# First norm with four tile buffers, and another order of prefix tiles in the recurrence's first step

### What does this kernel compute?

```python
def hybrid_layer(x, ...):
    h = rms_norm(x, norm_mix)
    u, q, k, v, g = split(h @ w_in)                  # u: S5 input; the rest: retention
    # S5: lam_bar = exp(lam*dt), b_bar = (lam_bar-1)/lam * b
    #     x_t = lam_bar * x_{t-1} + b_bar u_t  (complex, 64 groups x 64 states)
    #     y = gelu(Re(C x) + d*u); y = y * sigmoid(y @ w_glu + b_glu)
    # retention, chunks of 128 tokens: r_new = r * chunk_decay + (rotary(k) * k_decay)^T v
    x = x + concatenate([s5_out, ret_out]) @ w_out
    h2 = rms_norm(x, norm_ffn)
    gate, up = split(h2 @ w_ffn_in)
    return x + (silu(gate) * up) @ w_ffn_out         # then a last rms_norm
```

### What was edited?

In the first norm the tile buffers `xa` become four for the first eight tiles (two after that), and their loads are issued accordingly. The first tile is scaled within VectorE's coefficient chain, and `coefficients()` runs one tile later. ScalarE's head is split: from tile 3 on the square root stands after the eviction of the tile before. In every third step TensorE turns the tile ahead of its projection.

In the recurrence, prefix tiles 0 and 1 run ahead of `out(0, 0)`; tiles 2, 3 and 4 behind outputs 0, 2 and 4 of step 0; tiles 5 to 11 behind its last output (before, ten tiles lay in this step). `state_in(2, 0, 1)` and `state_in(2, 1, 0)` move behind the last output. The tiles get other slots and waits for their transfers, and the weight halves for the second pair of heads are loaded in the opposite order, with other waits.

```diff
-        xa = [at(base + 86016 + 8192 * i, "xa%d" % i, [128, D]) for i in range(2)]
+        xa = [at(base + o, "xa%d" % i, [128, D]) for i, o in enumerate((86016, 94208, 51200, 59392))]
+        XA = [t % 4 if t < 8 else t % 2 for t in range(NT)]
...
-            (base, base + 4096, base + 8704, base + 12800, mix_base + 23040, base + 43008, base + 47104))]
-        XSLOT = [4 + i % 3 if i < 6 else i % 2 if i < 16 else i % 4 for i in range(32)]
+            (base, base + 4096, base + 8704, base + 12800, mix_base + 32768, mix_base + 18432, base + 43008, base + 47104))]
+        XSLOT = [(5, 4, 6, 7, 4, 0, 1, 4, 0, 1, 4)[i] if i < 11 else (i + 1) % 2 if i < 18 else (i + 3) % 4 for i in range(32)]
+        XLAST = [max([-1] + [j for j in range(i) if XSLOT[j] == XSLOT[i]]) for i in range(32)]
...
-        XFROM = [0, 10, 20, 29, 32]
+        XFROM = [2, 12, 22, 30, 32]
+        BEHIND = [(0, 2, 4), range(6), range(6), (0, 1)]
...
-        W_AT = [2, 4, 6, 8, 10, 12, 14, 16]
+        W_AT = [3, 4, 6, 8, 10, 12, 14, 16]
...
+                sp.dma_start(out=xa[2][:], in_=xs[2]).then_inc(s_xa[2], 16)
...
+                sp.dma_start(out=xa[3][:], in_=xs[3]).then_inc(s_xa[3], 16)
...
-                    if t + 2 < NT:
+                    nxt = [t + 4] if t < 4 else [8, 9][t - 4:t - 3] if t < 6 else [t + 2] if 8 <= t < NT - 2 else []
+                    for u in nxt:
                         sp.wait_ge(n1["hb"], t + 1)
-                        sp.dma_start(out=xa[t % 2][:], in_=xs[t + 2]).then_inc(s_xa[t % 2], 16)
+                        sp.dma_start(out=xa[XA[u]][:], in_=xs[u]).then_inc(s_xa[XA[u]], 16)
...
-                    if n in (1, 2):
-                        sp.wait_ge(s_si, 6 + n)
-                    elif n in (3, 4, 5):
-                        sp.wait_ge(x_p, n - 2)
-                    elif n in (6, 7):
+                    if n == 1:
+                        sp.wait_ge(s_k, 8)
+                    elif n in (2, 3):
+                        sp.wait_ge(s_si, 5 + n)
+                    elif n in (5, 6):
                         sp.wait_ge(s_y, 6)
-                    elif n in (18, 19):
+                    elif n in (19, 20):
                         sp.wait_ge(s_y, 12)
                     elif n:
-                        sp.wait_ge(x_p, n - 1 if n < 18 else n - 3)
+                        sp.wait_ge(x_p, XLAST[n] + 1)
...
                 g.wait_ge(s_u, NU)
-                g.wait_ge(s_k, 8)
...
                 load_half(g, xw[0], s_kvw[1], XPAIR[0], 0, 1)
+                g.wait_ge(s_si, 8)
+                g.wait_ge(x_p, 4)
+                load_half(g, xw[1], s_kvw[0], XPAIR[1], 0, 1)
                 g.wait_ge(s_y, 6)
                 load_half(g, xw[1], s_kvw[0], XPAIR[1], 0, 0)
-                g.wait_ge(x_p, 6)
-                load_half(g, xw[1], s_kvw[0], XPAIR[1], 0, 1)
...
-                    if todo:
-                        project(*todo[0])
+                    if todo and t % 3:
+                        project(*todo.pop(0))
                     if t < NT:
                         turn(t)
-                    for g, ct in todo[1:]:
+                    for g, ct in todo:
                         project(g, ct)
...
                 state_in(1, 0, 0)
+                pre_tile(0)
                 state_in(1, 0, 1)
+                pre_tile(1)
                 state_in(1, 1, 0)
                 for cp in range(4):
                     n = XFROM[cp]
                     for g in range(6):
-                        if g == 4 and cp < 2:
-                            state_in(cp + 2, 0, 1)
-                        if g == 5 and cp < 2:
-                            state_in(cp + 2, 1, 0)
+                        if cp == 1 and g == 4:
+                            state_in(3, 0, 1)
+                        if cp == 1 and g == 5:
+                            state_in(3, 1, 0)
                         out(cp, g)
-                        if n + g < XFROM[cp + 1]:
-                            pre_tile(n + g)
+                        if g in BEHIND[cp]:
+                            pre_tile(n)
+                            n += 1
...
+                    if cp == 0:
+                        state_in(2, 0, 1)
+                        pre_tile(n)
+                        n += 1
+                        state_in(2, 1, 0)
-                    for i in range(n + 6, XFROM[cp + 1]):
+                    for i in range(n, XFROM[cp + 1]):
                         pre_tile(i)
...
# ScalarE, first norm
-                        a.wait_ge(s_xa[t % 2], 16 * (t // 2 + 1))
-                        norm_act_head(a, t, xa[t % 2][:], hb[t % 2][:], n1)
+                        a.wait_ge(s_xa[XA[t]], 16 * XN[t])
+                        norm_act_square(a, t, xa[XA[t]][:], hb[t % 2][:], n1)
+                        if t < 3:
+                            norm_act_sqrt(a, t, n1)
                     if 0 < t <= NT:
                         turned_out(t - 1)
+                    if 3 <= t < NT:
+                        norm_act_sqrt(a, t, n1)
...
# ScalarE, recurrence
+                pre_evict(0)
                 evict(1, 0, 0)
                 evict(1, 0, 1)
+                pre_evict(1)
...
-                        if g == 3 and cp < 2:
-                            evict(cp + 2, 0, 0)
-                            evict(cp + 2, 0, 1)
...
+                    if cp == 0:
+                        evict(2, 0, 0)
+                        evict(2, 0, 1)
...
# VectorE, inside the coefficient chain
+                v.wait_ge(s_gam, 16)
+                norm_dve_scale(v, 0, xa[0][:], hb[0][:], gam[:], n1)
...
-                    if t < NT:
-                        norm_dve_scale(v, t, xa[t % 2][:], hb[t % 2][:], gam[:], n1)
-                    if t == 1:
+                    if 0 < t < NT:
+                        norm_dve_scale(v, t, xa[XA[t]][:], hb[t % 2][:], gam[:], n1)
+                    if t == 2:
                         coefficients()
...
# VectorE, recurrence
+                    if cp == 1:
+                        n -= 2
                     v.wait_ge(s_sev, evicted(cp, 1, 1))
                     turn_in(cp, wzr, n + 2)
+                    if cp == 0:
+                        pre_rotate(1)
...
+                    if cp == 0:
+                        pre_rotate(2)
```

More of the change, by code:

```diff
@@ L149, in build @@
         bst_t = at(base + 67584, "bst_t", [128, 32, 2, 16])
-        xa = [at(base + 86016 + 8192 * i, "xa%d" % i, [128, D]) for i in range(2)]
+        xa = [at(base + o, "xa%d" % i, [128, D]) for i, o in enumerate((86016, 94208, 51200, 59392))]
+        XA = [t % 4 if t < 8 else t % 2 for t in range(NT)]
+        XN = [XA[:t + 1].count(XA[t]) for t in range(NT)]
         hb = [at(mix_base + 4096 * i, "hb%d" % i, [128, D], BF16) for i in range(2)]
@@ L193, in build @@
         xw = [halves("xw%d" % i, *o) for i, o in enumerate((
-            (base + 34816, mix_base + 27648), (base + 67584, base + 43008),
+            (base + 34816, mix_base + 24576), (base + 67584, base + 43008),
             (base + 34816, base + 51200), (base + 67584, base + 43008)))]
@@ L204, in build @@
         s_qgw = [sem("wqg%d_in" % i) for i in range(2)]
-        s_hTx = [sem("hTx%d_in" % i) for i in range(7)]
+        s_hTx = [sem("hTx%d_in" % i) for i in range(8)]
         s_xtab = [sem("xtab%d_in" % i) for i in range(3)]
@@ L221, in build @@
         s_id, s_lam, s_gam, s_misc, s_bc = [sem(x + "_in") for x in ("id", "lam", "gam", "misc", "bc")]
-        s_xa = [sem("xa%d_in" % i) for i in range(2)]
+        s_xa = [sem("xa%d_in" % i) for i in range(4)]
         s_hst = [sem("hT%d_out" % i) for i in range(6)]
@@ L289, in norm_dve_evict, with norm_act_square @@
                           ).then_inc(n["ev0"], 1)
-        def norm_act_head(a, t, x_t, hbt, n):
+        def norm_act_square(a, t, x_t, hbt, n):
             if t >= 2:
@@ L296, in norm_act_head, with norm_act_sqrt @@
             a.activation(out=hbt, in_=x_t, func=AF.Square, accum_out=small[:, 0:1]).then_inc(n["sq"], 1)
+        def norm_act_sqrt(a, t, n):
             a.wait_ge(n["ms"], t + 1)
@@ L512, in pre_tile @@
                     for k in range(16):
-                        ins = pe.matmul(ps[5 + n % 2][:], hTx[XSLOT[n]][:, k, :], xw[pi][k // 8][:, k % 8, :],
+                        ins = pe.matmul(ps[6 - n % 2][:], hTx[XSLOT[n]][:, k, :], xw[pi][k // 8][:, k % 8, :],
                                         start=(k == 0), stop=(k == 15))
@@ L637, in pre_evict @@
                         h = 2 * XPAIR[pi] + x
-                        ins = a.activation(out=xkx[n % 2][:, x * 128:(x + 1) * 128], in_=ps[5 + n % 2][:, x * 128:(x + 1) * 128],
+                        ins = a.activation(out=xkx[n % 2][:, x * 128:(x + 1) * 128], in_=ps[6 - n % 2][:, x * 128:(x + 1) * 128],
                                            func=AF.Copy, scale=xkd[:, t, h:h + 1])
@@ L642, in pre_evict @@
                         a.wait_ge(x_s, n - 1)
```

(26 more changed lines are left out.)

### What did one profiled run look like?

The page is one execution under the profiler, slowest core; times in us unless marked ns, Lnnn a source line. Parts: engine busy times, 40 slices in busy tenths (PEclk is TensorE's granted clock), DMA queues, the critical chain, the costliest instruction groups (busy, mean ns, idle before and its releaser), DMA issues.

```text
span 2009.7 us, 32396 instructions; the slowest of 8 cores (2004.5 to 2009.7 us)
## 1 busy us (share of the span) xinstructions
PE 1839.9 (92%) x12056; PEld 1007.6 (50%) x12056; DVE 846.0 (42%) x1566; ACT 461.5 (23%) x1090; POOL 291.5 (15%) x293
## 2 busy tenths in 40 slices
PE   1999376989999998899999999999999999999997
PEld 1656243445454554445545545554555455546653
DVE  6688885873455555125151122113211311231127
ACT  3654622323344444013100000000000000000024
POOL 3002101000333422010102200210121012101000
PEclk9999588999999999899999999999999999999999
DMA  9752329793745845771749853993598289809604
GB/s 219 218 155 72 68 69 161 163 217 128 96 58 62 108 82 114 184 81 20 103 48 138 116 67 48 135 119 36 83 128 105 21 111 120 105 1 126 63 22 168
DMA packets 308282, 207.88 MB, mean 103 GB/s; under 512 B 203040, under 2 KB 279200, under 8 KB 304416
## 3 DMA queue, kind: packets, MB, share of 16 engines
q0 software_dynamic: 263200, 111.16, 47.3%
q1 hardware_dynamic: 44928, 94.65, 15.5%
HBM read 289.12 MB, written 27.82 MB: 158 GB/s over the span
## 4 chain that ended last, share of the span: by engine, by line
PE 58%; ACT 0%; issue 0%; DVE 0%; DVEq 0%; ACTq 0%
PE ps L1528 34%; PE ps L1552 17%; PE ps L1505 6%; PE ps L270 0%; PE ps L1541 0%; DVE actT L1593 0%; ACT sil L1643 0%; ACT sqs L1649 0%; DVEq L1450 0%; ACT mixT L302 0%; ACT small L1656 0%; DVE small L1616 0%; DVE small L1619 0%; DVEq L1592 0%; ACTq L1642 0%
## 5 line engine op out<-in xcount | busy, mean ns | idle before, releaser
L1528 PE MATMUL ps<-mixT,wgu 128*128 128x384 bf16 x4224 | 689.0, 326 | 1.5 <-ACT mixT L302 1.3
L1528 PEld LDWEIGHTS ps<-mixT,wgu 128*128 128x128 bf16 x4224 | 413.1, 98 | 275.9 <-issue 1.8
L1552 PE MATMUL ps<-w,actT 128*128 128x512 bf16 x1584 | 342.8, 379 | 9.6 <-DVE actT L1593 9.6
L1593 DVE TENSOR_TENSOR actT<-sil,ps 128x384 bf16<-128x384 f32 x132 | 73.1, 554 | 598.3 <-ACT sil L1643 598.3
L1562 DVE TENSOR_TENSOR xn<-xn,ps 128x512 f32<-128x512 f32 x252 | 171.8, 686 | 261.1 <-PE ps L1552 177.1
L1643 ACT ACTIVATE sil<-ps 128x384 f32<-128x384 f32 x132 | 64.8, 491 | 908.3 <-PE ps L1528 908.3
L1552 PEld LDWEIGHTS ps<-w,actT 128*128 128x128 bf16 x1584 | 154.6, 98 | 197.2 <-issue 11.8
L1479 POOL DMA_DIRECT2D wgu<-w_f x88 | 101.0, 1153 | 596.7 <-PE ps L1528 533.2
L417 PE MATMUL ps<-ring,wblk 128*128 128x384 bf16 (+1 forms) x768 | 127.1, 325 | 16.6 <-ACT ring L573 12.6
L1199 PE MATMUL ps<-wqg,hTo 128*128 128x512 bf16 x576 | 137.4, 382 | 0.0
L513 PE MATMUL ps<-xw,hTx 128*128 128x512 bf16 x512 | 121.1, 392 | 17.8 <-DMA xw<-w_in 13.9
(11 more groups left out here) (227 smaller groups left out, 1651.4 us busy)
## 6 DMA issues: line engine op xcount, KB each, us to landing
wgu<-w_f POOLq DMA_DIRECT2D x88, 512.0 KB, 9.7
w<-w_f POOLq DMA_DIRECT2D x11, 2048.0 KB, 17.6
xa<-xs SPq DMA_DIRECT2D x17, 1024.0 KB, 8.2
hTx<-hT_d SPq DMA_DIRECT2D x32, 512.0 KB, 6.8
xw<-w_in POOLq DMA_DIRECT2D x20, 512.0 KB, 11.9
xn<-xs SPq DMA_DIRECT2D x9, 1024.0 KB, 10.6
y<-yo SPq DMA_DIRECT2D x18, 512.0 KB, 2.7
hT_d<-ring SPq DMA_DIRECT2D x17, 512.0 KB, 9.0
```

What stands on the lines that cost most here:

```text
L1528: ins = pe.matmul(ps[pb + x][:, 0:cn], wgu[fc % 3][:, k, x, :], h2T[:, k, c0:c0 + cn], start=(k == 0), stop=(k == 15))
L1552: ins = pe.matmul(ps[4 + cb][:], actT[k][:, ri * 128:(ri + 1) * 128], w2[k // 4][:, k % 4, cb * 512:(cb + 1) * 512], start=(k == 0), stop= ...
L1593: v.tensor_tensor(out=actT[fi][:, c0:c0 + cn], in0=sil[n % 2][:], in1=ps[(n % 2) * 2 + 1][:, 0:cn], op=ALU.mult).then_inc(s_act, 1)
```

### How long did it take before?

| | us |
|---|---|
| median of three runs | 2012.93 |
| the profiled execution, its own time | 2011.26 |
| its span on the slowest core (core 7) | 2009.7 |
| PE busy in the span | 1839.9 (92%) |
| DVE busy in the span | 846.0 (42%) |
| ACT busy in the span | 461.5 (23%) |
| PE busy, 0 to 60 us | 16.5 |
| PE busy, 60 to 200 us | 130.9 |
| PE busy, 200 to 260 us | 20.5 |
| PE busy, 260 to 460 us | 169.0 |

### Faster or slower?

Run time stayed within half a per cent, up by 0.4%.

The kernel became slower: 2021.63 us (median of 11 runs) against 2013.45 us for the kernel before, measured beside it, a ratio of 1.004 (95% interval 1.0027 to 1.0052). The forecast was 1994 us. In some executions the cores of one die run at a lower granted clock and take longer; ratios, and means over the cores, leave those out, while the medians of all runs include them. In the profiled execution the spans of the cores run from 2007.6 to 2016.8 us, before from 2004.5 to 2009.7.

The account below looks back on a forecast made before the run. The prediction took TensorE, running in order, to stand behind transfers and VectorE in both stretches. It took 4 us from the first norm and 15 from the recurrence: 2012.9 - 19 = 1994 us, range 1986 to 2003.

Parts of the forecast that it names:

- The failed step: First norm: earlier tiles share DMA with the fourth weight block, which lands up to 4 us later; nothing won before it.
- The square root behind the eviction: First norm, behind the fourth weight block: ScalarE no longer delays the turned tile's eviction; of 7 us waits, 4 us won.
- Two rotations ahead of the first output: Recurrence: two prefix tiles fill TensorE's idle time; their VectorE rotations, about 1.2 us each, shift the first output 2 to 3 us.
- Weights for tile 8 asked for earlier: Recurrence: tile 8's 13.93 us weight wait shrinks, tile 8 comes near 308 instead of 327 us; 15 us counted.
- The strongest way to the other side: Fourth weight block 8 us late, nearly every prefix tile waits 1 us: 2020 us; slower by over 0.2% given 0.03.

Follow-up runs that it names:

- the first four experiments: Against the kernel before: recurrence part alone, 0.9984; the change with tile loads two ahead, 0.9986, with coefficients turned in step 2, 1.0038, with rotations behind the releasing result, 0.9974.
- the last two: Against the kernel before: the first norm's part alone, 1.0059; the change with tile loads two ahead and rotations behind the releasing result, 0.9954.

### Why was the prediction wrong?

The main cause of the slowdown is the first norm: its part alone makes the kernel 0.59% slower (ratio 1.0059), about 12 us, because tile loads that are issued earlier (the third to the tenth tile four tiles ahead instead of two) take DMA time from the input weights. The recurrence's part alone wins only 0.16%, since 10.9 of the 15.5 us that its steps win are lost ahead of the first output.

1. *The failed step: early tiles share the DMA engines with the weights, but only the fourth block matters, which lands up to 4 us later; the first norm wins 4 us in all.* The fourth block did move by only 6 us (63.0 to 68.7 us after its issue). But the first landed 18 us later (23.6 to 41.9) and the middle ones too (median 42.1 to 60.0). TensorE stood 8.81 us for the second block, at the third projection, and behind that stood the turning of the first coefficients, for which VectorE waited 20.3 us in one piece. VectorE, busy 87.6 of the 100 us from 100 to 200 us before the change, cannot make that up: the first state product came 15.5 us later. With only the tile loads put back to two tiles ahead, the first block landed after 26.5 us, the first state product stood at 212.8 instead of 222.6 us, and the ratio was 0.9986. With the turning of coefficients alone put back, VectorE's long wait vanished, but the first state product came at 226.2 us and the ratio stayed at 1.0038: the weights are the cause, the order only the place.

2. *The square root behind the eviction takes away TensorE's waits for the ring, 7 us in three places, of which 4 us are won.* The waits did vanish from TensorE's list. In their stead it waits for the scaled tile (2.52, 3.06 and 3.65 us in three places), so VectorE set the pace of this stretch, and nothing of the 4 us is seen: from the second turning of coefficients to the first state product it took 133.6 us (88.47 to 222.09) against 131.2 before (77.49 to 208.68). The order of the square root was not tried alone.

3. *Two rotations ahead of the first output cost 2 to 3 us.* Undersized: the stage grew by 9.4 us on average and by 11.6 us on the slowest core. The rotations themselves are 1.2 us each as forecast; left out was that VectorE must first wait for tile 0, and tile 0 for its weights (VectorE's wait 9.35 us, TensorE's 8.31 us). Both weight halves are issued at 240.58 us, behind the fourth state product and 18.5 us behind the first; before, they went out 18.5 and 30.4 us behind it. The change brought only the second half forward, and tile 0 now needs them about 23 us sooner. With the rotations moved behind the result that releases the output, the stage fell to 54.8 us and the ratio to 0.9974. There VectorE's result is no longer what the output waits for: TensorE works without a pause from 277.13 us through tile 1 to the output at 282.30 (slowest core), so the 3 us that are left over the 51.7 of before lie with the two tiles ahead of it.

4. *Weights for tile 8 asked for earlier, tile 8 some 19 us earlier, 15 us won in the steps.* This held in the main: the two weight halves were asked for 17.7 and 27.0 us behind the first output instead of 38.4 and 42.0, the wait of 13.93 us is gone, tile 8 stands 14.9 us nearer to the first output (51.8 instead of 66.7), and the steps took 18.5 us less. A part of these 18.5 us is no gain but a move: two of the 32 tiles, some 3.6 us of TensorE each, now run ahead of the first output. In absolute time tile 8 came at 337.2 and not at 308 us, since the stages ahead of it were late.

5. *The strongest way to the other side: the early tiles hold the fourth weight block back by 8 us, the new slots make nearly every tile wait 1 us, and the kernel takes 2020 us.* It named the right transfers, but held the fourth block to be the harm, and the waits of the tiles for their own transfers came to only 5.4 us in three places. Its 2020 us lay near the result by a partly wrong way.

With both faults mended, tiles loaded two ahead and rotations behind, the same change takes 0.9954 of the time before (2006.25 us). What stays open is the rest of the first norm's loss: with the loads put back the first state product stands at 212.8 us, 5.7 us behind the kernel before on the first chip, but only 2.3 us behind the first norm of before on the same chip (210.5 us). VectorE still waits 9.1 us for the turned coefficients there, and the turning in its old place was not tried together with those loads. Open too is what the change itself takes on the chip of the repairs: it ran on one chip, they on two others.

### What carries over to other kernels?

When loads are moved earlier, list what else is in flight at that time and when each piece is needed: while the DMA engines are full, an earlier tile is a later weight, and the first piece can be hit far harder than the last. Then follow the late piece through the in-order list of its consumer to the engine with the least slack, for the damage shows there. And before work is put ahead of a critical result to fill idle time, check that its own inputs have landed by then; here the idle time was TensorE's, and the wait that came with the filling fell on VectorE, whose chain releases the result.

### What did the runs show of the hardware?

Two queues on full DMA engines did not share by bytes: from 20 to 47 us, after the change, the queue of the tiles moved 6.11 MB in 1393 packets (4.4 KB on average), which took 67.8% of the engines' time, and the queue of the weights moved 1.27 MB in 2500 packets (0.5 KB), which took 39.9%. The queue with the small packets got the larger number of packets and the smaller number of bytes.

The chip that a kernel runs on weighs as much as the change. The unchanged kernel took 2013.45, 2016.55 and 2021.46 us beside the three groups of runs. How far the cores of one execution lie apart differs too: the unchanged kernel showed 5.2 us in its one profiled execution on the first chip, 18.8 us (median) on the chip of the first four experiments and 11.2 us on that of the last two. So the 19.3 us between the fastest and the slowest core of the profiled run with the recurrence's part alone are not a trait of that kernel. With the rotations behind the result the cores lay 7.9 and 8.0 us apart on those two chips; where this comes from was not tried. A ratio of slowest cores can therefore move by some tenths of a percent while the mean of the cores stands still (0.9974 with a mean 1.3 us longer).
